# An earlier first projection, products on constants in TensorE's waits, and ScalarE's tables loaded by hand, in a fused two-part transformer kernel

### Which function is being tuned?

```python
# first block
u = x @ w_in                                        # 1024 -> 2560
y_a = a_b * causal_conv(a_c * a_v, 3 taps)
g = causal_conv(b_val * sigmoid(b_gate), 31 taps) + bias
y_b = silu(layer_norm(g))                           # over 512 channels
mix = concat(y_a, y_b) @ w_out                      # layer 0
mix = stick_breaking_attention(x, w_qkv, w_o)       # layer 1: 16 heads, log-sigmoid, cumulated sums, exp
x = layer_norm(ALPHA * x + mix)
x = layer_norm(ALPHA * x + moe(x))                  # router over 4 groups of 8 experts, best 2 of 32
# second block, both layers alike
h = h + hybrid_mixer(rmsnorm(h))                    # low-rank attention with rope, difference attention, block attention
h = h + cross_attention(rmsnorm(h), rmsnorm(mem))   # 4 heads over 256 memory rows
h = h + square(relu(rmsnorm(h) @ w1)) @ w2
return rmsnorm(h)
```

### Which lines change?

- SP loads all 12 slots before the parameters. PE transposes x first, into banks 4 to 7, and begins the projection bank by bank (`turn_ready`), with no barrier; it transposes the parameters behind the second block, and DVE copies them there, ahead of its wait for the gate. ACT and DVE split two tiles, then x, then more tiles. ACT builds the diagonals behind blocks 2 to 5.
- POOL loads the router's weights of layer 0 ahead of the convolution, those of layer 1 behind the router of layer 0. `rw` and `rbias` lie in other memory for that.
- `idle_work(count, bank)` multiplies two constants (identity and ones, 128x128 each) `count` times into a PSUM bank that is free there. It stands at some twenty places in the code, of which those in the second block run once for each layer.
- Every table load of ACT is written out. In the attention one set with both Exp and Ln is used.

The diff, cut. The two memory tables change only by the place of `rw` and `rbias`.

```diff
@@ barrier, stages, SP
-            def barrier(self):
+            def barrier(self, between=None):
                 self.e.drain().then_inc(self.own_stage, 1)
                 self.k += 1
+                if between is not None:
+                    between()
...
-        ROUTER_FROM, POS_FROM, MEM_FROM, FINAL_FROM = (2, 6), 9, (2, 14), ...
+        ROUTER_DONE, POS_FROM, MEM_FROM, FINAL_FROM = 2, 8, (1, 13), ...
...
-            for n in range(2):
+            for n in range(RAW):
                 load(n, before[n])
...
-            for n in range(2, len(before)):
+            for n in range(RAW, len(before)):
@@ POOL
                 norm_params(2 * layer, ("ln_mix_g", "ln_mix_b"), layer)
+                if layer == 1:
+                    for s in STAGES:
+                        pool.wait_ge(s, ROUTER_DONE)
+                pool.dma_start(rw[:, :, 0:NG], ...).then_inc(router_loaded, 16)
+                pool.dma_start(rw[:, :, NG:NR], ...).then_inc(router_loaded, 16)
+                pool.dma_start(rbias[:, 0:NG], ...).then_inc(router_loaded, 16)
+                pool.dma_start(rbias[:, NG:NR], ...).then_inc(router_loaded, 16)
                 if layer == 0:
-                    pool.wait_ge(dve_stage, 1)
+                    pool.wait_ge(prm_read, 1)
                     pool.wait_ge(conv_in, 1)
...
-                pool.wait_ge(dve_stage, ROUTER_FROM[layer])
-                pool.wait_ge(act_stage, ROUTER_FROM[layer])
-                pool.wait_ge(pe_stage, ROUTER_FROM[layer])
-                pool.dma_start(...)
...
                 norm_params(2 * layer + 1, ("ln_ffn_g", "ln_ffn_b"), layer)
@@ PE
+            def idle_work(count, bank):
+                for _ in range(count):
+                    mm(PS[:, bank, 0:P], ident[:, :], ones[:, :], True, True)
...
-            def turn(src, kts=KT, wait=True, b0=0, pieces=1, signal=turned):
+            def turn(src, kts=KT, wait=True, b0=0, pieces=1, signal=turned, idle=None):
+                if idle:
+                    idle_work(*idle)
...
             pe.wait_ge(consts, 4)
-            pe.wait_ge(params, 16 * PARAM_LOADS)
             pe.wait_ge(h_ready, 16)
-            pe.transpose(PS[:, 7, 0:P], prmA[:, :], ident[:, :])
-            pe.transpose(PS[:, 7, 2 * P:3 * P], prmC[:, :], ident[:, :])
-            pe.transpose(PS[:, 7, P:2 * P], prmB[:, :], ident[:, :]).then_inc(turned, 1)
-            turn(x, wait=False)
-            me.barrier()
+            turn(x, wait=False, b0=4)
+            me.fresh = KG
+            idle_work(7, 3)
             for nb in range(E_IN // TW):
                 cols_pair(TW)
+                if nb == 1:
+                    pe.wait_ge(params, 16 * PARAM_LOADS)
+                    pe.transpose(PS[:, 7, 0:P], prmA[:, :], ident[:, :])
+                    pe.transpose(PS[:, 7, 2 * P:3 * P], prmC[:, :], ident[:, :])
+                    pe.transpose(PS[:, 7, P:2 * P], prmB[:, :], ident[:, :]).then_inc(prm_turned, 1)
+            idle_work(14, 5)
             me.wait(conv_in)
-            me.wait(diag_ready, E_IN // TW)
+            me.wait(diag_ready, E_IN // TW - 1)
...
+            idle_work(30, 5)
             me.wait(conv_b_done)
...
+            idle_work(11, 5)
             me.wait(sq_ready)
...
-            me.barrier()
-            def router_and_experts(layer):
-                turn(yrow, b0=4, pieces=2)
+            me.barrier(lambda: idle_work(14, 7))
+            def router_and_experts(layer, idle):
+                turn(yrow, b0=4, pieces=2, idle=idle)
...
+                idle_work(10, 2)
                 me.wait(member_ready)
...
-                me.barrier()
+                me.barrier(lambda: idle_work(12, 2))
...
                 overflow(layer)
-                me.barrier()
+                me.barrier(lambda: idle_work(20, 3) if layer == 0 else None)
...
-            router_and_experts(0)
-            turn(yrow, b0=4, pieces=2, signal=y_turned)
+            router_and_experts(0, (7, 7))
+            turn(yrow, b0=4, pieces=2, signal=y_turned, idle=(14, 3))
+            idle_work(12, 3)
             me.fresh = KG
...
             def sb_scores(h):
+                if h == SB_GROUP + 2:
+                    idle_work(22, 7)
...
                 if h % SB_GROUP == 0:
+                    idle_work((14, 12, 10, 8)[h // SB_GROUP], 7)
                     pe.wait_ge(share_ready, h // SB_GROUP + 1)
...
-            me.barrier()
+            me.barrier(lambda: idle_work(13, 0))
             wide(ah, al, KT)
-            router_and_experts(1)
+            router_and_experts(1, (12, 0))
...
-                turn(xn, b0=4, pieces=2)
+                turn(xn, b0=4, pieces=2, idle=(14, 0))
...
-                turn(cq, 3)
+                turn(cq, 3, idle=(17, 3))
...
                 for rows in (qrow, krow):
+                    if rows is qrow:
+                        idle_work(20, 7)
                     me.wait(rows_ready)
...
-                turn(xn, b0=4, pieces=2)
+                turn(xn, b0=4, pieces=2, idle=(14, 0))
...
-                me.barrier()
+                me.barrier(lambda: idle_work(12, 0))
                 wide(ah, al, KT)
-                turn(xn, b0=4, pieces=2)
+                turn(xn, b0=4, pieces=2, idle=(13, 0))
@@ ACT: table(name) is act.preload_act_table_set(name)
+            act.preload_act_table_set("sigmoid_and_others")
...
+            me.pump(1)
+            split_banks(KT, 4)
             me.pump(CNV - 1)
-            me.wait(turned)
-            split_banks(KT)
-            me.barrier()
...
-                n_diag = len(PE_TAPS)
-                for i in range(j * n_diag // len(IN_ORDER), (j + 1) * n_diag // len(IN_ORDER)):
+                n_diag, j0 = len(PE_TAPS), max(j - 1, 0)
+                if j == 1:
+                    me.wait(prm_read)
+                for i in range(j0 * n_diag // 4, j * n_diag // 4):
...
             act.drain().then_inc(mix_copied, 1)
+            table("sqrt_and_others")
...
                 root()
+                table("exp_and_others")
                 g0 = 16 * layer
...
+                table("silu_and_others")
                 me.barrier()
                 GU, DOWN, TURN = 0, 2, 3
                 n0 = me.n
-                f(sil[:, 0, 0:1], ident[:, 0:1], ACT.Silu)
...
+                table("sqrt_and_others")
                 me.barrier()
...
+            table("natural_log_exp_and_others")
...
@@ DVE
+            dve.memset(pa[:, :, 0:CONV_A - 1], 0.0)
+            dve.memset(pb[:, :, 0:CONV_B - 1], 0.0)
+            me.pump(1)
+            tt_copy = dve.tensor_copy
+            split_banks(KT, 4, each=True)
             me.pump(CNV - 1)
-            me.wait(turned)
-            tt_copy = dve.tensor_copy
+            me.gemm_pair(KG, False)
+            me.gemm_pair(KG, False)
+            me.wait(prm_turned)
             tt_copy(colA[:, :], PS[:, 7, 0:P])
             tt_copy(colB[:, :], PS[:, 7, P:P + 4 * CONV_B])
             tt_copy(colC[:, :], PS[:, 7, 2 * P:2 * P + LN_COLS])
-            split_banks(KT)
-            me.barrier()
-            dve.memset(pa[:, :, 0:CONV_A - 1], 0.0)
-            dve.memset(pb[:, :, 0:CONV_B - 1], 0.0)
-            me.gemm_pair(KG, False)
-            me.gemm_pair(KG, False)
+            dve.drain().then_inc(prm_read, 1)
             me.wait(gate_sig)
```

More of the change, by code:

```diff
@@ L273, in build @@
         params = sem("params")
+        prm_turned, prm_read = sem("prm_turned"), sem("prm_read")
         consts = sem("consts")
@@ L436, in build @@
         OVF_HALF, OVF_LOADS = 2 * KT + 8, 2 * (2 * KT + 8)
-        ROUTER_FROM, POS_FROM, MEM_FROM, FINAL_FROM = (2, 6), 9, (2, 14), len(before) + len(middle) + 2 * n_moe + len(after) - 2 * FF // TW * KG
+        ROUTER_DONE, POS_FROM, MEM_FROM, FINAL_FROM = 2, 8, (1, 13), len(before) + len(middle) + 2 * n_moe + len(after) - 2 * FF // TW * KG
         block = ctx.enter_context(nc.Block())
@@ L1104, in _, with table @@
             me = Engine(act, act_link, act_stage, STAGES, round_tile)
+            act.preload_act_table_set("sigmoid_and_others")
             def f(out_, in_, func, **kw):
                 return act.activation(out_, in_, func, **kw)
+            def table(name):
+                act.preload_act_table_set(name)
             def root():
@@ L1272, in _ @@
             me.barrier()
+            table("trig_and_small")
             me.wait(sin_in)
```

15 lines of the change are left out of this document (10 added, 5 removed).

### What does the profiler show before the change?

One profiled execution on the slowest core, in us unless ns is written; L12 is line 12 of the kernel. 1 busy time (PEld: TensorE's weight loads), 2 busy tenths in 40 slices (PEclk: granted clock), 3 DMA queues, 4 the chain that ended last, 5 costly groups with the idle time before them and its releaser, 6 DMA issues.

```text
span 2393.8 us, 30705 instructions
## 1 busy us (share of the span) xinstructions
PE 2011.4 (84%) x11899; PEld 1474.2 (62%) x11899; DVE 894.0 (37%) x1859; ACT 729.6 (30%) x1194; POOL 81.2 (3%) x100
## 2 busy tenths in 40 slices
PE   5878988888877689888888486987999979988998
PEld 5755444444476565444444286876889868777996
DVE  3952101011064441111111355663544545644543
ACT  4321101010144411110000144543545445444553
POOL 1910000000000000000000000000000000000000
PEclk9978999999988779999999787989999989899999
DMA  7156999999961159999999552323465542233552
GB/s 260 45 214 265 422 422 422 422 422 422 416 215 62 26 240 399 422 422 422 422 422 422 230 153 93 114 89 97 149 191 180 144 139 80 89 114 111 186 173 77
DMA packets 147037, 575.34 MB, mean 240 GB/s; under 512 B 12626, under 2 KB 24860, under 8 KB 97788
## 3 DMA queue, kind: packets, MB, share of 16 engines
q1 hardware_dynamic: 144732, 566.75, 62.1%
q0 software_dynamic: 2208, 7.28, 1.1%
HBM read 572.93 MB, written 1.05 MB: 240 GB/s over the span
## 4 chain that ended last, share of the span: by engine, by line
PE 60%; DMA 20%; DVE 8%; SPq 5%; ACT 4%; issue 2%; DVEq 0%; ACTq 0%; POOL 0%; PEldq 0%; PEld 0%; POOLq 0%
PE PS L634 56%; DMA raw_more<-in_expert_w_up_dram 11%; DMA raw<-in_expert_w_up_dram 8%; SPq L502 4%; PE PS L713 2%; DVE gb L1545 2%; DVE w_lo L1427 1%; ACT L1107 1%; ACT sp L1107 1%; ACT PS L1107 1%; PE PS L1034 1%; PE PS L970 0%; ACT w_hi L1102 0%; SPq L447 0%; DMA rbias<-in_router_expert_b_dram 0%
## 5 line engine op out<-in xcount | busy, mean ns | idle before, releaser
L1427 DVE TENSOR_TENSOR w_lo<-raw,w_hi 128x1024 fp32r<-128x1024 f32 (+3 forms) x324 | 378.9, 1178 | 361.7 <-ACT w_hi L1102 359.4
L1102 ACT ACTIVATE w_hi<-raw 128x1024 fp32r<-128x1024 f32 (+3 forms) x324 | 325.5, 1015 | 336.6 <-PE PS L634 313.1
L634 PE MATMUL PS<-ah,w_hi 128*128 128x256 f32 x1216 | 351.3, 289 | 8.7 <-DVEq L403 6.4
L634 PE MATMUL PS<-al,w_hi 128*128 128x256 f32 x1216 | 348.7, 287 | 0.0
L634 PE MATMUL PS<-ah,w_lo 128*128 128x256 f32 x1216 | 348.3, 286 | 0.0
L634 PEld LDWEIGHTS PS<-ah,w_hi 128*128 128x128 f32 x1216 | 238.6, 196 | 10.1 <-issue 9.6
L634 PEld LDWEIGHTS PS<-al,w_hi 128*128 128x128 f32 x1216 | 238.5, 196 | 0.1
L634 PEld LDWEIGHTS PS<-ah,w_lo 128*128 128x128 f32 x1216 | 238.2, 196 | 0.0
L634 PE MATMUL PS<-raw_more,xe 128*32 128x512 f32 x1024 | 137.5, 643 | 51.8 <-DMA raw_more<-in_expert_w_up_dram 51.7
L634 PE MATMUL PS<-raw,xe 128*32 128x512 f32 x1024 | 134.7, 638 | 45.9 <-DMA raw<-in_expert_w_up_dram 44.2
L634 PE MATMUL PS<-w_hi,ah 128*128 128x512 f32 (+4 forms) x408 | 158.6, 389 | 14.5 <-DVEq L403 9.8
(11 more groups left out here) (323 smaller groups left out, 2530.8 us busy)
## 6 DMA issues: line engine op xcount, KB each, us to landing
raw<-in_expert_w_up_dram SPq DMA_DIRECT2D x128, 1024.0 KB, 25.9
raw_more<-in_expert_w_up_dram SPq DMA_DIRECT2D x128, 1024.0 KB, 26.2
raw<-in_expert_w_down_dram SPq DMA_DIRECT2D x64, 1024.0 KB, 23.3
raw_more<-in_expert_w_down_dram SPq DMA_DIRECT2D x64, 1024.0 KB, 22.5
raw<-in_mlp_w_dram SPq DMA_DIRECT2D x128, 512.0 KB, 4.4
raw<-in_cross_wkv_dram SPq DMA_DIRECT2D x32, 512.0 KB, 4.3
raw<-in_odd_w_qkv_dram SPq DMA_DIRECT2D x24, 512.0 KB, 7.9
raw<-in_even_w_in_dram SPq DMA_DIRECT2D x20, 512.0 KB, 9.4
```

Of the source, the lines that this page charges most:

```text
L634: return pe.matmul(outp, lhsT, rhs, start=start, stop=stop, skip_group_check=True)
L1102: act.activation(tile_view(w_hi, d % CNV, d), tile_view(raw, slots[n], d), ACT.Copy).then_inc(hi_ready, 1)
L1427: dve.tensor_tensor(tile_view(w_lo, d % CNV, d), tile_view(raw, slots[n], d), tile_view(w_hi, d % CNV, d), ALU.subtract).then_inc(lo_ready, 1)
```

### How long did it take before?

| | us |
|---|---|
| median of 3 executions | 2394.11 (2392.8 to 2397.28) |
| the profiled execution | 2395.47 |
| its span in the profile | 2393.8 |
| PE busy | 2011.4 (84%) |
| DVE busy | 894.0 (37%) |
| ACT busy | 729.6 (30%) |
| mean granted TensorE clock | 0.909 of full speed |

### What did the forecast say?

Bound by expert stretches ending with their last load, elsewhere by a TensorE, VectorE and ScalarE relay where each wait counts. Terms sum to 81.0 us: 2395.5 to 2314.5, as median 2313; range 2290 to 2345.

### Did it help?

The kernel now needs 3.1% less time.

The changed kernel takes 2321.82 us, the median of 4 executions (2320.14 to 2322.92); the kernel before, on the same chip, 2395.7 (4 executions, 2392.8 to 2404.2). The ratio is 0.9685, 95% interval 0.9659 to 0.9711: 3.15% less, some 74 us. The profiled execution is the one of 2320.14 (span 2318.4, mean granted clock 0.945; before 2393.8 and 0.909). The spans differ by 75.4 us, where the prediction had 81.0.

What follows compares the result with a forecast made beforehand.

Steps and rivals of the forecast that it cites:

- rival (b): Start gains little because parameters or the second block's tiles come late, some 10 us: 2323 to 2333; chance 0.08.
- The start: Up to the channel means: x loaded and transposed first, first product near 12.5, clock held; 19.5 us gained, bounds 15 and 21.
- Means and output product: Behind the taps: channel means and output product at full clock; 3.6 us gained, bounds 0.5 and 5.
- Router of layer 0: Up to the gather: early loads, hidden table load, full-speed transposes and passes; 10.2 us gained, bounds 6 and 12.
- The carry through the experts: Expert stretches: their loads can start as much earlier, since the DMA engines rest before them; the whole 33 us carries.
- Behind the experts of layer 0: Up to the qkv products: added products outlast the wait despite a saved table load; 2 us lost, between 3 gained and 5 lost.
- Router of layer 1: Behind the attention's output product: turn, passes and ranking at full instead of half speed; 4 us gained, bounds 0 and 5.
- Second block: Two layers: table loads removed (5.1), the clock held in products and turns (19); 24 us gained, bounds 5 and 29.
- Price of a product: One product on constants, two passes, at every fill: 0.28 us at full clock, 0.45 at half, bounds 0.24 and 0.49.
- rival (c): Slower: products cost 0.49 us, do not hold the clock and outlast their waits by 90 us; about 2440; chance 0.06.
- (a): All fills: they hold the clock badly, so the clock terms give a third of 41 us; 2340; chance 0.17.
- (d): Nine turns: a filled turn is still followed by cold products, 10 us lost in all; 2323; chance 0.05.

Runs made afterwards that it cites:

- run 5: The changed kernel with layer 0's four router loads issued behind its convolution on GpSimd's queue, without any wait for a stage: 2314.54 us, ratio 0.9667.
- run 4: The changed kernel with each router's loads issued where they were before the change, with the waits for the stage ahead: 2324.66 us, ratio 0.9704.
- run 2: The changed kernel with all 444 products on constants left out: 2346.32 us, ratio 0.9802.
- run 3: The changed kernel with activation tables loaded where the compiler puts them, as before the change: 2338.26 us, ratio 0.9775.
- run 8: The changed kernel with neither products on constants nor tables loaded; early start and early router loads stay: 2373.39 us, ratio 0.9915.
- run 7: The changed kernel with each count of products on constants doubled, 888 instead of 444: 2383.39 us, ratio 0.9953.
- run 10: A repeat of the changed kernel with layer 0's router loads behind its convolution without a wait, traced again: 2316.53 us, ratio 0.9667.
- run 1: The changed kernel with the 29 parameters issued behind eight tiles instead of twelve: 2319.9 us, ratio 0.9691.
- run 6: The changed kernel with the 105 products on constants ahead of the experts of layer 0 left out: 2324.37 us, ratio 0.9704.

### Why was the prediction right or wrong?

- **Total and range.** 2313 was forecast and 2321.82 came, inside 2290 to 2345. The forecast case held in mechanism for most stages; the start went by rival (b), with the gating product at 43.76 where 37 was expected, for a reason that (b) did not name. That the total is nearer than its terms is luck: 13.8 us that were missing, in the start, the means and the second block above all, stand against 8.2 that came unforeseen, most of them behind the experts of layer 0. In run 5 too, whose total is within 2 us of the forecast, the start is no longer short, but the second block is.
- **The start (19.5, measured 12.1): the step that failed.** The prediction put the four router loads at nothing: "they have 100 us to land, past the tiles on the same DMA engines, which are needed later than they land". The tiles were needed at once, and the loads slowed them. It also took the parameters to be there some 25 us into the run. Their issue took 11.7 us, as it said, but the issue of the twelve tiles ahead of them took 19.0, so it began only at 20.37 and the last parameter was late by 2.96 us. And it gave "10 us of slack" to the parameters but never asked what is queued behind them: tile 12, which VectorE must split ahead of its gating product. Runs 4 and 5 show the cause: without the early loads the same queue, in the same order, makes the term 19.8. The 2.1 us that the term took from the clock are not seen while the tiles are late: without products at the start the clock was 0.58 from 12 to 16 in run 2, and the gating product came at 41.53, no later than with them.
- **Means and output product (3.6, measured 1.8).** Its parts, 1.8 and 1.7, make 3.5. The means were cold again, 3.56 against 3.80: the fill of 30 ended 2.4 us ahead of VectorE's sum, and the clock was 0.50 from 110.5 on. The same rest left them warm in run 5 (2.01) and run 3 (2.01), and cold in run 4 (3.67); what decides is not shown. The output product won its part, 23.82 instead of 25.41.
- **Router of layer 0 (10.2, measured 10.3).** Right, with VectorE's rows as the limit that it named: they end at 152.0, TensorE's passes at 150.8. Run 4 prices the loads: of the 12.2 won from the means to the gather 11.0 go when they are late. So the terms behind it were not independent: the late loads also make the passes cold (7.04 instead of 3.73).
- **The carry through the experts (0, measured -0.8 and 0.7).** Right. The rest of the DMA engines was enough; of the 33.5 us in run 5 32.6 carried.
- **Behind the experts of layer 0 (-2, measured 3.8): the sign was wrong.** The step said that TensorE is free only when "its branch ends", 6.2 us after the last product, and that the products cost 0.45 at first. The 6.20 of the chain was not TensorE's: the products start at 637.18, right behind the last product, at full clock, and the 34 end 1.4 us ahead of the turn. 1.4 of the gain lie ahead of the turn, where the table load went (1.28), and 2.5 behind it: 76.2 before, 73.75 now. Without fills run 2 takes 75.25 there and run 8 73.66, by where the clock came back; so the fills' part is between nothing and 2.5.
- **Attention (17.5, measured 18.8).** Right in both parts: tables 11.5 (13.2 by run 3), clock 6 (6.8 by run 2).
- **Router of layer 1 (4, measured 3.9).** The number came by a trade. The turn stayed cold, 3.59 against 3.67, where 1.3 was taken; the 32 passes gave 3.0, where 2.3 was taken.
- **Second block (24, measured 20.4).** The mechanism held, the clock term was too large: 13 where about 19 was taken. The attention of heads has no fill inside, and the turn of its output still takes 3.65.
- **Price of a product (0.28 and 0.45, measured 0.24).** The nearest row above, the gather's 0.25 a pass, was far off for packed constants; so rival (c) was out, as run 7 confirms from the other side. The sites that (c) lists give 61 us past their waits at 0.49, not the 90 that it took.
- **Rivals (a) and (d).** The products give 24.5 of the 41 taken for the clock, 60%, not the third of (a). A filled turn is followed by warm products, 0.36 and 0.28 at 1553.83, so (d) did not come. The Trainium skill (TensorE: Matmul & The Clock Gate, Part 4: PE-mode transpose) says that transposes do not count as work for the clock. The row at 1553.83 does not decide that, as products on constants ended 0.62 us ahead of the turn. Run 8 does not agree with the page: at 657.7 the clock rose to 1.00 when nothing but the 16 transposes had run since a rest of 11.50 us; the measurement decides.

### What carries over to other kernels?

A load that is moved early is not free because it is needed late: ask which transfers share the engines with it when it starts, and put it where they rest. Fill a wait up to its end: a fill that stopped 2.1 to 2.4 us short of it left the clock to chance here. And of a part's price, take what it is worth beside the other parts: here tables and fills lost 10 us to each other.

### What was not expected of the hardware?

- With 162 KB of short rows on GpSimd's queue the DMA engines moved a third less for 8 us (264 against 391 GB/s, at a busy share of about 1 in both).
- SyncE's issue of a tile load took 0.46 us at first and 4.50 for the ninth: the twelve tiles took 19.0 us to issue, and 13.3 without the router loads.
- A rest of 2.1 us ahead of the same turn, that of the second router, left it cold in some executions (3.6 us in the changed kernel and runs 3, 5 and 10) and warm in others (2.0 in runs 1, 4 and 6).
